# Six weight splits of the gate stage moved from ScalarE to VectorE, with a new order of the work around them

## The diff under test

`SPLIT_BY_DVE` names halves 24 to 29. For them ScalarE's `hi` returns at once, and VectorE's `lo` makes the high part itself with a copy, then the low part. The lambda series (softplus of 12 columns), which VectorE ran in pieces between the halves of the loop before, now runs after that loop as one chain in which each step waits for the one before. The order of `silu`, `hi` and `y_up` on ScalarE, and of `lo`, `lru_square`, `gate_out`, `lru_scan` and `gated_h_lo` on VectorE, is new.

```diff
@@ -64,6 +64,7 @@
     return 2 * chunk + 2 * sum(h <= 2 * chunk + 2 * g for g, h in enumerate(H_RI))
 
 
+SPLIT_BY_DVE = range(24, 30)
@@ -209,7 +210,7 @@
             sem(n) for n in ("lru_a", "lru_t", "lru_aa", "lru_m", "lru_s", "lru_bx", "lru_b", "lru_h", "lru_silu"))
         gate_raw, y_f, y_hi, y_lo = sem("gate_raw"), sem("y_f"), sem("y_hi"), sem("y_lo")
         qg_ready = sem("qg_ready")
-        hn_inv = sem("hn_inv")
+        hn_inv, hi_dve = sem("hn_inv"), sem("hi_dve")
         v_raw, tok_raw = sem("v_raw"), sem("tok_raw")
         sq_add, sq_sum = sem("sq_add"), sem("sq_sum")
         q_raw, hn_sq, hn_sum, hn_std, hn_tok, hn_turn, hn_done = (
@@ -894,7 +895,7 @@
 
             def hi(n, i=0, step=0):
 
-                if n >= half_of(C_END):
+                if n >= half_of(C_END) or n in SPLIT_BY_DVE:
                     return
                 src, landed, count = source(n)
                 act.wait_ge(landed, count + i * (16 * step // 4))
@@ -1019,15 +1020,11 @@
             act.wait_ge(lam_ready, 1)
             for g in range(LG):
                 decay(g)
-                hi(24 + g)
             act.preload_act_table(ACT.Sqrt)
             lru_root(0)
-            hi(28)
             lru_root(1)
             lru_root(2)
-            hi(29)
             lru_root(3)
-            hi(30)
             act.preload_act_table(ACT.Silu)
 
             def silu(c):
@@ -1043,17 +1040,17 @@
                 act.wait_ge(y_f, g + 1)
                 f(wide(a_hi[:, 8 + 3 * g:11 + 3 * g, :]), tiles(XB + 3 * g, 3), ACT.Copy).then_inc(y_hi, 1)
 
-            for c in range(4):
+            silu(0)
+            silu(1)
+            silu(2)
+            for c in (3, 4, 5):
+                hi(24 + 2 * c)
                 silu(c)
-            hi(31)
-            hi(32)
-            y_up(0)
-            silu(4)
-            hi(33)
-            y_up(1)
-            silu(5)
-            hi(34)
-            hi(35)
+                if c == 4:
+                    y_up(0)
+                hi(25 + 2 * c)
+                if c == 4:
+                    y_up(1)
             y_up(2)
             y_up(3)
             for n in range(36, 40):
@@ -1312,7 +1309,13 @@
                     return
                 src, landed, count = source(n)
                 w = src.shape[-1]
-                dve.wait_ge(hi_done, n + 1 + i * step)
+                if n in SPLIT_BY_DVE:
+                    dve.wait_ge(landed, count)
+                    dve.wait_ge(ring_free, n - RING + 1)
+                    dve.tensor_copy(w_hi[:, n % RING, 0:w], src).then_inc(hi_dve, 1)
+                    dve.wait_ge(hi_dve, n - SPLIT_BY_DVE[0] + 1)
+                else:
+                    dve.wait_ge(hi_done, n + 1 - sum(m < n for m in SPLIT_BY_DVE) + i * step)
                 dve.tensor_tensor(w_lo[:, n % RING, 0:w], src, w_hi[:, n % RING, 0:w].bitcast(F32), ALU.subtract)\
                     .then_inc(w_done, 1)
 
@@ -1432,41 +1435,6 @@
                 dve.wait_ge(xbh, c + 1)
                 low(8 + 2 * c, tiles(XB + 2 * c, 2), 2).then_inc(xbl, 1)
 
-            e, den, z, z2, ser, big = (lam[:, j, :] for j in range(1, 7))
-
-            def lam_ratio(n):
-                if n == 9:
-                    dve.wait_ge(lam_e, 2)
...
-            def lam_series(n):
-                if 12 <= n < 18:
...
-                if n == 19:
-                    lam_after(14)
-                    dve.tensor_scalar(lam[:, 7, :], ser, -LRU_C, 1.0, ALU.mult, ALU.mult).then_inc(lam_ready, 1)
-
             x_end = {half_of(c) + 1: c for c in range(6)}
             for n in range(half_of(C_G)):
                 if n - 1 in x_end:
@@ -1485,8 +1453,30 @@
                                                      par_a[:, w:w + 1], x[:, tap:T], ALU.mult, ALU.add)\
                                 .then_inc(conv_x if tap == CONV - 1 else conv_s, 1)
                 lo(n + 4)
-                lam_ratio(n)
-                lam_series(n)
+
+
+
+            steps = [0]
+
+            def lam_op(op):
+
+                steps[0] += 1
+                op.then_inc(lam_step, 1)
+                dve.wait_ge(lam_step, steps[0])
+
+            dve.wait_ge(lam_e, 2)
+            e, den, z, z2, ser, big = (lam[:, j, :] for j in range(1, 7))
+            lam_op(dve.tensor_scalar(den, e, 2.0, 1.0, ALU.add, ALU.mult))
+            lam_op(dve.reciprocal(z, den))
+            lam_op(dve.tensor_tensor(z, z, e, ALU.mult))
+            lam_op(dve.tensor_tensor(z2, z, z, ALU.mult))
+            lam_op(dve.tensor_scalar(ser, z2, 1.0 / 15.0, 1.0, ALU.mult, ALU.mult))
+            for odd in range(13, 1, -2):
+                lam_op(dve.scalar_tensor_tensor(ser, ser, 1.0 / odd, z2, ALU.add, ALU.mult))
+            lam_op(dve.scalar_tensor_tensor(ser, ser, 1.0, z, ALU.add, ALU.mult))
+            lam_op(dve.tensor_scalar(big, par_a[:, LAM:LAM + LT], -1.0, 0.0, ALU.mult, ALU.max))
+            lam_op(dve.scalar_tensor_tensor(ser, ser, 2.0, big, ALU.mult, ALU.add))
+            dve.tensor_scalar(lam[:, 7, :], ser, -LRU_C, 1.0, ALU.mult, ALU.mult).then_inc(lam_ready, 1)
 
             def lru_square(g):
 
@@ -1521,36 +1511,36 @@
                 low(8 + 3 * g, tiles(XB + 3 * g, 3), 3).then_inc(y_lo, 1)
 
             lo(24)
+            lo(25)
             gate_out(0)
             lru_square(0)
-            lo(25)
-            lru_square(1)
             lo(26)
             gate_out(1)
+            lru_square(1)
+            lo(27)
             lru_square(2)
-            lo(27)
             lo(28)
             gate_out(2)
             lru_square(3)
+            lo(29)
             lru_scan(0)
-            lo(29)
+            lru_scan(1)
             lo(30)
-            lru_scan(1)
+            lru_scan(2)
             lo(31)
+            lru_scan(3)
             gated_h_lo(0)
             lo(32)
+            gated_h_lo(1)
             lo(33)
-            lru_scan(2)
-            gated_h_lo(1)
             dve.wait_ge(par_t, 3)
             dve.tensor_copy(par_b[:, :], bank[6][:, 0:ROWS_B]).then_inc(par_ready, 1)
             dve.wait_ge(par_ready, 3)
             dve.tensor_scalar(q_gain[:, :], par_b[:, Q_G:Q_G + 1], SCALE, 1.0, ALU.mult, ALU.mult).then_inc(qg_ready, 1)
             lo(34)
-            lru_scan(3)
-            lo(35)
             gated_h_lo(2)
             gated_last()
+            lo(35)
             gated_h_lo(3)
             for n in range(36, 40):
                 lo(n)
```

More of the change, by code:

```diff
@@ L1433, in xb_lo @@
                 low(8 + 2 * c, tiles(XB + 2 * c, 2), 2).then_inc(xbl, 1)
-            e, den, z, z2, ser, big = (lam[:, j, :] for j in range(1, 7))
-            def lam_after(step):
-                dve.wait_ge(lam_step, step)
-            def lam_ratio(n):
-                if n == 9:
-                    dve.wait_ge(lam_e, 2)
[L1444 to L1455, removed]
-            def lam_series(n):
-                if 12 <= n < 18:
[L1459 to L1465, removed]
-                if n == 19:
-                    lam_after(14)
-                    dve.tensor_scalar(lam[:, 7, :], ser, -LRU_C, 1.0, ALU.mult, ALU.mult).then_inc(lam_ready, 1)
             x_end = {half_of(c) + 1: c for c in range(6)}
```

## The program it belongs to

```python
u = rmsnorm(x, norm_g) @ w_in
xb, gate = u[..., :LRU_WIDTH], u[..., LRU_WIDTH:]        # 1536 each
xb = causal_depthwise_conv(xb, conv_w, conv_b)
r = sigmoid(blockwise(xb, wr) + br);  i = sigmoid(blockwise(xb, wi) + bi)
log_a = -LRU_C * r * softplus(-lam)
a = exp(log_a)
b = sqrt(-expm1(2.0 * log_a)) * (i * xb)
_, hs = associative_scan(_linear_combine, (a, b), axis=1)  # h = a*h + b
y = hs * silu(gate)
return x + y @ w_out
```

## Baseline

| what | value |
|---|---|
| time, median of 3 (lowest, highest) | 872.73 us (871.04, 874.52) |
| profiled execution: its own time, its span | 871.04 us, 868.6 us |
| TensorE matmul busy | 834.7 us, 96% |
| VectorE busy | 560.6 us, 65% |
| ScalarE busy | 461.6 us, 53% |
| GpSimd busy | 136.2 us, 16% |
| granted TensorE clock, mean | 0.993 |

### Profiler output for the unedited kernel

The page is one execution under the profiler, slowest core; times in us unless marked ns, Lnnn a source line. Parts: engine busy times, 40 slices in busy tenths (PEclk is TensorE's granted clock), DMA queues, the critical chain, the costliest instruction groups (busy, mean ns, idle before and its releaser), DMA issues.

```text
span 868.6 us, 17107 instructions
## 1 busy us (share of the span) xinstructions
PE 834.7 (96%) x6667; PEld 801.4 (92%) x6667; DVE 560.6 (65%) x808; ACT 461.6 (53%) x711; POOL 136.2 (16%) x166
## 2 busy tenths in 40 slices
PE   5999799899998999999998999999998999999998
PEld 5999799888797999999997998988998999999998
DVE  6986985966657766666448655456487666666442
ACT  5679744677744544444344455545745444444333
POOL 9324612215404000000004012000004000000001
PEclk9999899999999999999999999999999999999998
DMA  8624455452245566665654544344544666666641
GB/s 252 199 73 149 125 182 176 151 166 74 74 127 162 173 194 173 190 178 184 182 181 133 169 136 146 97 143 129 151 141 143 195 196 192 177 185 186 178 143 49
DMA packets 103959, 135.83 MB, mean 156 GB/s; under 512 B 5032, under 2 KB 92512, under 8 KB 103904
## 3 DMA queue, kind: packets, MB, share of 16 engines
q1 hardware_dynamic: 102288, 133.26, 50.6%
q0 software_dynamic: 1456, 1.75, 0.8%
q10 hardware_dynamic: 160, 0.05, 0.0%
HBM read 133.99 MB, written 1.05 MB: 155 GB/s over the span
## 4 chain that ended last, share of the span: by engine, by line
PE 78%; DVE 7%; issue 0%; ACT 0%; DVEq 0%
PE bank L484 63%; PE bank L492 7%; DVE a_lo L1351 4%; PE bank L691 2%; PE bank L672 1%; DVE w_lo L1316 1%; PE bank L684 1%; DVE xres L1338 1%; PE bank L842 1%; PE bank L692 1%; PE bank L830 1%; DVE arena L1620 0%; PE bank L877 0%; PE bank L884 0%; DVE a_lo L1321 0%
## 5 line engine op out<-in xcount | busy, mean ns | idle before, releaser
L484 PE MATMUL bank<-a_hi,w_hi 128*128 128x256 f32 (+1 forms) x1848 | 529.6, 287 | 15.5 <-DVE w_lo L1316 7.5
L484 PE MATMUL bank<-a_lo,w_hi 128*128 128x256 f32 (+1 forms) x1848 | 523.7, 283 | 0.0
L484 PE MATMUL bank<-a_hi,w_lo 128*128 128x256 f32 (+1 forms) x1848 | 523.5, 283 | 0.0
L1316 DVE TENSOR_TENSOR w_lo<-stage,w_hi 128x1024 fp32r<-128x1024 f32 x250 | 310.1, 1249 | 232.5 <-ACT w_hi L893 232.4
L484 PEld LDWEIGHTS bank<-a_hi,w_hi 128*128 128x128 f32 x1848 | 355.2, 192 | 25.0 <-issue 9.0
L893 ACT ACTIVATE w_hi<-stage 128x1024 fp32r<-128x1024 f32 x250 | 260.8, 1053 | 191.3 <-PE bank L484 160.1
L484 PEld LDWEIGHTS bank<-a_lo,w_hi 128*128 128x128 f32 x1848 | 355.4, 192 | 0.0
L484 PEld LDWEIGHTS bank<-a_hi,w_lo 128*128 128x128 f32 x1848 | 355.3, 192 | 0.0
L893 ACT ACTIVATE arena<-arena 128x512 f32<-128x512 f32 (+4 forms) x63 | 37.8, 605 | 74.9 <-DVE arena L1383 42.9
L427 POOL TENSOR_TENSOR arena<-xres 128x512 f32<-128x512 f32 x16 | 18.6, 1175 | 373.7 <-DVE xres L1338 373.7
L492 PE MATMUL bank<-w_hi,a_hi 128*128 128x256 f32 x208 | 61.7, 297 | 6.0 <-DVE a_lo L1351 4.3
(11 more groups left out here) (169 smaller groups left out, 592.2 us busy)
## 6 DMA issues: line engine op xcount, KB each, us to landing
stage<-ffn_w_gate SPq DMA_DIRECT2D x44, 512.0 KB, 3.8
stage<-ffn_w_up SPq DMA_DIRECT2D x44, 512.0 KB, 3.8
stage<-ffn_w_down SPq DMA_DIRECT2D x44, 512.0 KB, 3.6
stage<-w_in SPq DMA_DIRECT2D x40, 512.0 KB, 3.5
stage<-a_w_in SPq DMA_DIRECT2D x24, 512.0 KB, 4.5
stage<-b_w_in SPq DMA_DIRECT2D x16, 512.0 KB, 3.6
stage<-a_w_out SPq DMA_DIRECT2D x12, 512.0 KB, 4.0
stage<-b_w_out SPq DMA_DIRECT2D x8, 512.0 KB, 3.6
```

Source lines behind the costliest of these rows:

```text
L484: mm = pe.matmul(dst, w[:, slot, c:c + P], a[:, k, :] if isinstance(k, int) else wide(a[:, bass.ds(k, 1), :]), start=start and n == 0, sto ...
L1316: dve.tensor_tensor(w_lo[:, n % RING, 0:w], src, w_hi[:, n % RING, 0:w].bitcast(F32), ALU.subtract)\
```

## Timing with the edit

The edit cost 0.65% of the run time.

The changed kernel takes 878.73 us (median; 876.76 to 879.77) against 872.79 us before: a ratio of 1.0065, 95% interval 1.0039 to 1.0092. It is 0.65% slower. The profiled execution took 881.79 us with a span of 879.7 us; it is about 3 us above the median, with extra low-clock stretches outside the stage (0.93 in its first 25 us, 0.83 between 160 and 170 us), so its 11 us of longer span is not the 6 us of the median. The stage is best judged by the first residual addition behind it. In the lines of the profile PE stands for TensorE's matmuls, PEld for its weight loads, DVE for VectorE, ACT for ScalarE and POOL for GpSimd.

What follows compares the result with a forecast made beforehand. TensorE bounds 70 to 125 us, with at most about 9.8 us recoverable; the gain is about 3.5 us with 1.2 us copies, 7.5 at half that price, less up to 2.8 for clock. Forecast 867.5 us, range 863 to 872.5.

Steps and rivals of the forecast that it cites:

- What bounds the stage: Between 70 and 125 us TensorE is the limit; its waits and lost clock give back at most about 9.8 us.
- The long wait is one of order: TensorE's 4.9 us wait: VectorE scanned group 0 before the next subtraction, and ScalarE's high part stood behind a root.
- 3 us ahead of half 24, so this alone should be absorbed: Chained lambda series on VectorE: some 15 dependent steps, 3 us before half 24, absorbed since its copy skips ScalarE's first decay.
- Six copies cost at most 1.2 us each: High-part copies of halves 24 to 29 on VectorE: 1024 columns, at most about 1.2 us each, 7.2 in all.
- ScalarE's decays and roots then run without copies between them: On ScalarE, with halves 24 to 29 whole on VectorE, decays and roots run uninterrupted; no size of its own.
- Halves 28 to 32 arrive 0.4 to 2 us late: With copies of 1.2 us on VectorE, these halves still come late for TensorE; gain about 3.5 us.
- its walk of the new order: VectorE's new order followed through: gain about 3.5 us with 1.2 us per copy, about 7.5 at half that price.
- one dip of 2.8 us at most: TensorE's granted clock, 0.72 between 100 and 110 us before; another dip takes up to 2.8 us of the gain.
- The strongest way to the other side: VectorE's 10 us extra work limits halves 28 to 36; several short waits, clock falls; about 875 us; no separate chance given.

## Review

### Why the prediction was wrong

The prediction forecast 867.5 us (863 to 872.5); the kernel took 878.73 us, 0.65% slower than before. The main cause is twofold and was shown by adding and putting back parts of the change. Chaining the lambda series behind the loop costs 0.29% (875.00 us when it is the only change to the kernel before). VectorE's new order from the first scan on, in which halves 30 to 32 stand behind the scans, costs about 0.4% (with the series back in place, the old order from the first scan on moved the ratio from 1.0048 to 1.0007). With both put back, and the six copies still on VectorE, the kernel is level with before: 1.0007 (0.9994 to 1.0020).

**What bounds the stage: right.** TensorE is the limit, and the end moves by its waits and its clock. From 66 us to the end of the stage it waited 11.4 us for low parts and gate copies instead of 7.0, and it was busy for 75.69 us instead of 72.85 with the same matmuls, mostly because its clock was down for longer (0.91 against 0.94 on average from 80 to 135 us). Together these are the 7.31 us by which the stage ended later in the profiles.

**"The long wait is one of order": right about VectorE, wrong about ScalarE.** The prediction also said that the high part of the half came late. In the kernel before, ScalarE made the high part of half 29, the half that TensorE waited for, in time:

```profile
91.66 1.04 ACT L893 ACTIVATE w_hi<-stage 128x1024 fp32r<-128x1024 f32 x1
```

It was done at 92.7 us, and VectorE began the subtraction only at 99.76 us, behind a square and a scan. The new order did remove this wait, but for this half a relieved ScalarE had nothing to give.

**"3 us ahead of half 24, so this alone should be absorbed": wrong.** This step, on the chained lambda series, looked at half 24, which is indeed in time. But ScalarE's decays wait for the last step of the series; roots, scans and the gated result follow from them. The first decay, before and after:

```profile
73.68 2.51 ACT L893 ACTIVATE arena<-arena,lam 128x256 f32<-128x256 f32 x6
...
76.21 9.71 ACT L894 ACTIVATE arena<-arena,lam 128x256 f32<-128x256 f32 x24 [2.54 <-DVE lam L1479]
```

With the series as the only change the decays start at 76.30 us, and the first scan and the end of the stage came 2.6 us later. The size was short too: the chain ran from 71.40 to 76.17 us, 4.8 us, not 3, since one of its 12-column steps took 1.85 us instead of 0.17. The kernel before already had two such steps, of 1.84 us at 60.49 us and 1.83 us at 63.25 us.

**"Six copies cost at most 1.2 us each": wrong as a bound, but not what cost the time.** Alone a copy took 0.69 us, a little over half of the bound. Beside a GpSimd multiply three of them took 1.95 to 2.34 us, so the six took 8.3 us. The Trainium skill, "VectorE: DVE Perf Modes", section on mode 2x_2P, has a one-source SBUF copy deliver two results per cycle. The trace agrees, with 1024 columns from SBUF in 0.69 us where 512 from PSUM took 0.68. Between 72 and 122 us VectorE's idle time ahead of its subtractions fell from 8.3 to 0.2 us: the copies and the chained series used up the slack. The copies as the only change to the kernel before cost at most 0.2% (ratio 1.0000, 0.9986 to 1.0014; medians 0.2% apart).

**"ScalarE's decays and roots then run without copies between them": true and worth nothing.** The decays did run in one piece (9.71 us), but the roots behind them need VectorE's squares, and ScalarE waited 9.6 us for those. The expected gain turned into that wait.

**"Halves 28 to 32 arrive 0.4 to 2 us late": mis-sized.** The prediction does not say what its walk of the new order allowed for a scan; it allowed the clock one dip of 2.8 us at most. Three scans of 256 columns, 1.84 us with GpSimd idle, took about 3.4 to 3.5 us each time, and halves 30 to 32 became ready 4.5 to 5.4 us apart, where TensorE takes 2.9 us per half. TensorE did not wait for halves 28 and 29, but 2.7 us for half 27, 4.7 us for half 30 and 2.4 us for half 32, and three times its clock fell to the lower level (1.2 GHz). With VectorE's old order from the first scan on as the only part put back, 11.0 us of waits, in pieces of at most 2.7 us, came with a granted clock of 1.00 throughout the stage in the profile, and the kernel took 874.48 us. So the lumps of the waits count beside their sum, but how much of the 0.4% is clock is not settled: two of the three falls of the changed kernel came with its waits of 2.7 and 2.4 us, and waits of 2.3 to 2.7 us in the kernels with a part put back passed without a fall.

**The strongest way to the other side** (VectorE becomes the limit, waits multiply, the clock falls) describes much of what happened. Its time of about 875 us is 4 us too low and lies within 0.5% of the kernel before, which had a chance of 0.38; slower by more, which is what happened, had 0.08.

What stays open: the new order up to half 29 (the subtractions of halves 25, 27 and 29 ahead of squares and scans) and ScalarE's new order were never run alone. Together with the copies they cost at most 0.2%. With the copies back on ScalarE, and the series still chained, the order up to half 29 makes a 4.4 us wait of TensorE for a gate copy.

### What to carry to other kernels

A short serial chain is priced by what waits for its last step, not by the next item on its own engine: here 4.8 us of 12-column work moved the whole stage by 2.6 us. When work is moved to an engine, first count its slack in that very stage, and add up its operations with the times that they have beside its neighbours, not alone. Work that feeds the bottleneck should be spaced by the bottleneck's own period: the kernel before had two subtractions between the first and the second scan and three between the second and the third, the changed kernel none and one. Long waits are dear twice: in the profiles of the eight kernels here, each of the seven waits of 3.5 us or more in this stage came with a fall of TensorE's clock, two of the five between 2.3 and 2.8 us did, and no shorter one.

### What the runs showed of the hardware

VectorE's operations took much longer when they overlapped GpSimd's multiplies. GpSimd in the changed kernel (timeline):

```profile
72.44 1.85 POOL L405 TENSOR_TENSOR arena<-arena 128x768 f32<-128x768 f32 x1 [3.19 <-ACT arena L894]
77.59 1.76 POOL L410 TENSOR_TENSOR arena<-arena 128x768 f32<-128x768 f32 x1 [3.30 <-ACT arena L894]
...
107.96 2.71 POOL L421 TENSOR_TENSOR arena<-arena 128x768 f32<-128x768 f32 x1 [1.21 <-DVE arena L1494]
112.46 2.74 POOL L421 TENSOR_TENSOR arena<-arena 128x768 f32<-128x768 f32 x1 [1.79 <-DVE arena L1494]
```

A 12-column step of the series that fell behind the multiply at 72.44 us took 1.85 us, as long as the multiply. The copy issued at 77.95 us, during the multiply at 77.59 us, took 1.96 instead of 0.69 us and ended 0.56 us after it. The scans at 108.92 and 113.42 us overlap the two last multiplies and took 3.46 and 3.50 us; three scans of the same shape with GpSimd idle took 1.84 us in the kernel before (timeline of VectorE):

```profile
103.65 1.84 DVE L1504 TENSOR_TENSOR_SCAN arena<-arena 128x256 f32<-128x256 f32 x3
```

The Trainium skill, "SBUF — State Buffer", section "SBUF: two separate sides", says that a VectorE operation in a two-port mode, or with two SBUF inputs against a GpSimd operation that reads SBUF, and a GpSimd operation take a port pair as an exclusive lock for the whole instruction, whichever starts first. The traces agree: the 12-column step took 1.85 us behind a multiply of 1.85 us. That the multiplies are the cause was read from overlaps in time; no run took them away.

The same wait can cost differently. TensorE waited about 2.7 us near 92 us both in the changed kernel and in the one with VectorE's old order from the first scan on, whose programs are the same up to there. In the former the clock then fell (TensorE alone: length, busy us, clock, DMA share, GB/s):

```profile
92.00:94.00 2.00, 0.00 (x0) 1.00 0.00 0
94.00:96.00 2.00, 1.90 (x12) 0.73 0.31 57
96.00:98.00 2.00, 2.00 (x11) 0.50 0.76 215
```

In the latter it did not:

```profile
92.00:94.00 2.00, 0.00 (x0) 1.00 0.00 0
94.00:96.00 2.00, 1.94 (x16) 1.00 0.32 77
96.00:98.00 2.00, 1.79 (x15) 1.00 0.74 201
```

So of the 3.73 us by which these two profiles differ at the end of the stage (153.13 against 149.40 us), the part of this first dip does not come from the order. The timed ratios, not these two profiles, carry the verdict.
